# A Conformer-style layer: the merge's gates as hyperbolic tangents, and the convolution's input stored four blocks side by side

## What was changed

The merge's gates become tanh of half the argument, with `sigmoid(x) = (1 + tanh(x/2)) / 2`: VectorE forms `(t + 1) * y`, and the factor one half moves to the addition to `h`. The eight SiLUs of the first half move from the end of the branches into the merge's first step, those of the second half to its own first step, and the layer norm's VectorE work is spread over the steps. The order of TensorE's groups in the merge stays as it was. `a` lies in DRAM as two sets of four blocks, the four blocks' values of a token side by side; a half's four chunks are stored with one transfer and a stack is loaded with one (before: one store a chunk, four loads a stack). The channels of the convolution are reordered on the host to suit. In SBUF a stack now has the four blocks side by side too, so that the moving operand of the convolution's matmuls steps by 4 elements. The halo's temporaries get a ring of their own, two gates of the merge go to another ring, and the start loads the second tile earlier and normalises its chunks in pieces.

```diff
-    a_d = nc.dram_tensor("a", [DC, P, HALO + NH * TT], BF16, kind="Internal").ap()
+    a_d = nc.dram_tensor("a", [2, P, HALO + NH * TT, 4], BF16, kind="Internal").ap()
...
-    stack = sregb[:, 0:NSTACK * 4 * SCOLS].rearrange("p (r g n) -> p r g n", g=4, n=SCOLS)
+    stack = sregb[:, 0:NSTACK * 4 * SCOLS].rearrange("p (r n g) -> p r n g", g=4, n=SCOLS)
...
+def merge_steps(p):
+    return [(n, i, w) for i in range(4) for n in (2 * p, 2 * p + 1) for w in "ba"]
+def shifted(rows):
+    return bass.AP(tensor=rows.tensor, offset=rows.offset, ap=[[4, 4]] + [list(a) for a in rows.ap])
...
                         for q in range(8):
                             for g in range(4):
                                 m = pe.matmul(psum[b][32 * g:32 * g + 32, :], wc[:, 4 * cc + g, q, :],
-                                              stack[:, r % NSTACK, g, 4 * q:4 * q + TT], q == 0, q == 7)
+                                              stack[:, r % NSTACK, 4 * q:4 * q + TT, g], q == 0, q == 7)
...
         def act_glu(p):
+            waiting = None
             for iu in range(2):
                 for n in halves(p, True):
                     for c in range(4 * iu, 4 * iu + 4):
                         act_sig(n, "ag", "asig", V_BIN + 8, c, "a")
-                        if n != "H" and c > 4 * iu:
-                            act_store_a(n, c - 1)
+                        if c == 4 * iu + 1 and waiting is not None:
+                            act_store_a(*waiting)
...
+                act.dma_start(a_d[u, :, HALO + n * TT:HALO + (n + 1) * TT, :], am[:, n % 2, u]).then_inc(a_out[n % 2][u], (n, u))
...
         def act_stack(r):
-            for j in range(4):
-                act.dma_start(stack[32 * j:32 * j + 32, r % NSTACK, :, :],
-                              a_d[c, :, n * TT + 1 + j:n * TT + 1 + j + SCOLS].rearrange("(g p) t -> p g t", p=32)).then_inc(stack_in[r % NSTACK], (n, c, j))
+            rows = a_d[u, 32 * b:32 * b + 32, n * TT + 1:n * TT + 1 + SCOLS, :].rearrange("p t g -> p (t g)")
+            act.dma_start(stack[:, r % NSTACK], shifted(rows)).then_inc(stack_in[r % NSTACK], (n, c))
...
+        def act_gate(n, ps_name, label, bias, c):
+            out = gate_ring(n, label, c).open(act, (n, "mix", label, c), dve_step, (n, "mix", "merged", c))
+            out = gate_of(n, label, c, out)
+            act.wait_ge(group, (n, "mix", ps_name, c))
+            act.activation(out, ps_of(n, "mix", ps_name, c), AF.Tanh, bias=halfb[:, bias + c:bias + c + 1], scale=0.5).then_inc(
+                act_step, (n, "mix", label, c))
...
         def act_merge(p):
+            a, b = 2 * p, 2 * p + 1
+            for n, i, w in merge_steps(p):
...
+                if (n, i, w) == (a, 0, "b"):
+                    act_conv_out(a, (0, 1, 2, 3))
+                    act_gate(a, "gb", "gbs", 8, 0)
+                    act_conv_mean(b)
+                    act_conv_out(a, (4, 5))
+                    act_gate(a, "gb", "gbs", 8, 1)
+                    act_conv_out(a, (6, 7))
+                    act_conv_root(b)
+                    act_warm(AF.Silu)
...
+                if (n, i, w) == (b, 0, "b"):
+                    act_conv_out(b, range(DC))
...
+        def dve_gated(n, c, gate, branch, label):
+            t = gate_of(n, gate, c)
+            dve.wait_ge(act_step, (n, "mix", gate, c))
+            dve.wait_ge(group, (n, "mix", branch, c))
+            dve.scalar_tensor_tensor(t, t, 1.0, psum[bank[n, "mix", branch, c]][:, :], ALU.add, ALU.mult).then_inc(dve_step, (n, "mix", label, c))
...
+                if (n, i, w) == (a, 0, "b"):
+                    dve_conv_mean(b)
+                if (n, i, w) == (a, 0, "a"):
+                    dve_conv_norm(b, (0, 1))
+                    dve_conv_norm(b, (2, 3))
+                if (n, i, w) == (b, 0, "b"):
+                    dve_conv_norm(b, (4, 5))
+                    dve_conv_norm(b, (6, 7))
...
             sp_load_h(0)
-            sp.wait_ge(slot_cast[0], 0)
+            sp.wait_ge(group, (0, "ffn1", ("sum", 6)))
             sp_load_h(1)
```

More of the change, by code:

```diff
@@ L31 @@
 NSTACK = 4
+NTMPH = 4
 LATE = ()
@@ L242, in build_program @@
     warm = sb("warm", [P, 2], F32)
+    halfb = sb("halfb", [P, 16], F32)
     sqb = sb("sqb", [P, TT], BF16)
+    tmpH = sb("tmpH", [P, NTMPH, HALO], F32)
     tmpf = sb("tmpf", [P, NTMP, TT], F32)
@@ L334, in build_program @@
     xs_in = count("xs_in", 16)
-    a_out = [count("a_out%d" % i, 16) for i in range(16)]
+    a_out = [[count("a_out%d_%d" % (h, u), 16) for u in range(2)] for h in range(2)]
     stack_in = [count("stack_in%d" % i, 16) for i in range(NSTACK)]
-    landed = {k: count("landed_" + k, 16) for k in ("vecs", "vb", "prep", "xh", "mem", "ah")}
+    landed = {k: count("landed_" + k, 16) for k in ("vecs", "vb", "prep", "xh", "mem", "ah0", "ah1")}
     before = {}
@@ L350, in build_program, with gate_ring, gate_of @@
     slot_freed = {}
+    def gate_ring(n, label, c):
+        return sqs if n % 2 == 1 and label == "gbs" and c < 2 else tmps
+    def gate_of(n, label, c, i=None):
+        ring = gate_ring(n, label, c)
+        i = ring.at[n, "mix", label, c] if i is None else i
+        return (sqf if ring is sqs else tmpf)[:, i, :]
     def direct(n, what):
@@ L558, in pe_merge @@
         def pe_merge(p):
[L559 to L563, removed]
+            wb, wa = {}, {}
+            for n, i, w in merge_steps(p):
+                cs = (2 * i, 2 * i + 1)
+                if w == "b":
+                    if n == 2 * p:
+                        wb[i] = take(p, ("gb", i))
+                    for cc, c in enumerate(cs):
                         b = banks.open(pe, (n, "mix", "yb", c), dve_step, (n, "mix", "t2", c))
-                        pe_group(b, TT, (n, "mix", "yb", c), DC, lambda k: wb[:, k, cc * P:(cc + 1) * P], lambda k: vm[:, n % 2, k, :],
+                        pe_group(b, TT, (n, "mix", "yb", c), DC, lambda k: wb[i][:, k, cc * P:(cc + 1) * P], lambda k: vm[:, n % 2, k, :],
                                  lambda k: (dve_step, (n, "mix", "m", k)))
@@ L568, in pe_merge @@
                         b = banks.open(pe, (n, "mix", "gb", c), act_step, (n, "mix", "gbs", c))
-                        pe_group(b, TT, (n, "mix", "gb", c), DC, lambda k: wb[:, k, 256 + cc * P:256 + (cc + 1) * P],
+                        pe_group(b, TT, (n, "mix", "gb", c), DC, lambda k: wb[i][:, k, 256 + cc * P:256 + (cc + 1) * P],
                                  lambda k: xn_of(n)[:, k, :], None, late)
-                    for cc in range(2):
-                        c = 2 * i + cc
+                    if n == 2 * p + 1:
+                        drop(p, ("gb", i), (n, "mix", "gb", 2 * i + 1))
+                else:
+                    if n == 2 * p:
+                        wa[i] = take(p, ("ga", i))
+                    for cc, c in enumerate(cs):
                         b = banks.open(pe, (n, "mix", "ga", c), act_step, (n, "mix", "gas", c))
-                        pe_group(b, TT, (n, "mix", "ga", c), DC, lambda k: wa[:, k, 256 + cc * P:256 + (cc + 1) * P],
+                        pe_group(b, TT, (n, "mix", "ga", c), DC, lambda k: wa[i][:, k, 256 + cc * P:256 + (cc + 1) * P],
                                  lambda k: xn_of(n)[:, k, :])
-                    for cc in range(2):
-                        c = 2 * i + cc
+                    for cc, c in enumerate(cs):
                         b = banks.open(pe, (n, "mix", "ya", c), dve_step, (n, "mix", "t1", c))
-                        pe_group(b, TT, (n, "mix", "ya", c), DC, lambda k: wa[:, k, cc * P:(cc + 1) * P],
+                        pe_group(b, TT, (n, "mix", "ya", c), DC, lambda k: wa[i][:, k, cc * P:(cc + 1) * P],
                                  lambda k: caccb[:, n % 2, k, 0:TT], lambda k: (act_step, (n, "conv", "s", k)))
+                    if n == 2 * p + 1:
+                        drop(p, ("ga", i), (n, "mix", "ya", 2 * i + 1))
                     if p == 0 and i == 1 and n == 0:
                         pe_mem()
[L583 to L586, removed]
+                    if p == 0 and i in (1, 2) and n == 1:
+                        pe_kv("k" if i == 1 else "vv")
         def pe_out(p):
@@ L747, in act_start @@
             act.activation(sq_H, h_H, AF.Square).then_inc(act_step, ("H", "ffn1", "sq", 7))
+            act_root(1, "ffn1")
+            act_root("H", "ffn1")
         def act_ffn(p, t):
@@ L788, in act_sig @@
         def act_sig(n, ps_name, label, bias, c, free):
-            out = tmp_H if n == "H" else tmpf[:, tmps.open(act, (n, "mix", label, c), dve_step, (n, "mix", free, c)), :]
-            if n == "H" and c > 0:
-                act.wait_ge(dve_step, ("H", "mix", free, c - 1))
+            if n == "H":
+                out = tmpH[:, tmpHs.open(act, (n, "mix", label, c), dve_step, (n, "mix", free, c)), :]
+            else:
+                out = tmpf[:, tmps.open(act, (n, "mix", label, c), dve_step, (n, "mix", free, c)), :]
             act.wait_ge(group, (n, "mix", ps_name, c))
```

(125 more changed lines are left out.)

73 lines of the change are left out of this document (33 added, 40 removed).

## The computation

```python
h = h + 0.5 * swiglu(rms_norm(h, ffn1_norm), ffn1_w_gu, ffn1_w_down)
n = rms_norm(h, mix_norm)
p = n @ w_in + b_in
a_val, a_gate, b_u, b_v, g_a, g_b = split(p)          # 6 x 1024 columns
# branch A
a = a_val * sigmoid(a_gate)
a = causal_depthwise_conv(a, conv_w, conv_b)          # width 31
y_a = silu(layer_norm(a, conv_ln_g, conv_ln_b)) @ w_a_out
# branch B
v = layer_norm(gelu(b_v), sgu_ln_g, sgu_ln_b)         # then, by chunks of 128 tokens, in 4 groups:
y_b = (gelu(b_u) * (tril(sgu_w) @ v + sgu_b)) @ w_b_out
# merge
merged = sigmoid(g_a) * y_a + sigmoid(g_b) * y_b
h = h + merged @ w_out
h = h + memory_cross_attention(rms_norm(h), rms_norm(mem))
h = h + 0.5 * swiglu(rms_norm(h), ffn2_w_gu, ffn2_w_down)
y = rms_norm(h, final_norm)
```

## Baseline

| | before |
|---|---|
| median of 3 runs | 3401.96 us |
| profiled execution | 3421.33 us, span 3419.8 us (slowest core), the eight cores 3386.5 to 3419.8 us |
| TensorE busy | 3316.8 us, 97% of the span |
| VectorE busy | 1188.8 us, 35% |
| ScalarE busy | 1076.6 us, 31% |
| GpSimd busy | 534.7 us, 16% |
| ScalarE table loads | 117, 1.283 us each |
| loads of the stacks, ScalarE's queue | 256 of 135.0 KB, median 5.4 us from issue to landing |
| mean granted TensorE clock of the profiled core | 0.980 |

### Its profile

One profiled execution on the slowest core, in us unless ns is written; L12 is line 12 of the kernel. 1 busy time (PEld: TensorE's weight loads), 2 busy tenths in 40 slices (PEclk: granted clock), 3 DMA queues, 4 the chain that ended last, 5 costly groups with the idle time before them and its releaser, 6 DMA issues.

```text
span 3419.8 us, 48422 instructions; the slowest of 8 cores (3386.5 to 3419.8 us)
## 1 busy us (share of the span) xinstructions
PE 3316.8 (97%) x17631; PEld 1508.6 (44%) x17631; DVE 1188.8 (35%) x1902; ACT 1076.6 (31%) x1796; POOL 534.7 (16%) x471
## 2 busy tenths in 40 slices
PE   7999889999999999999999999999999999899998
PEld 2444335444444443444444444444444444344443
DVE  2113443542332245353142135535233224535322
ACT  3112363342121236253221124535312113625211
POOL 0002040222100204031120012112211010403101
PEclk8899899999999999999999999999999999999999
DMA  9547877576661244223243137222236124522211
GB/s 208 145 98 177 187 170 151 125 193 148 185 197 55 100 129 124 77 72 124 88 161 124 59 117 174 84 76 92 97 115 191 60 88 131 134 74 75 75 60 70
DMA packets 104231, 411.17 MB, mean 120 GB/s; under 512 B 12480, under 2 KB 53696, under 8 KB 72384
## 3 DMA queue, kind: packets, MB, share of 16 engines
q1 hardware_dynamic: 47376, 300.25, 25.1%
q0 software_dynamic: 9504, 63.97, 11.5%
q10 hardware_dynamic: 47120, 43.86, 5.9%
HBM read 386.99 MB, written 85.00 MB: 138 GB/s over the span
## 4 chain that ended last, share of the span: by engine, by line
PE 86%; DVE 4%; issue 3%; ACT 3%; DMA 2%; ACTq 1%; DVEq 0%; POOL 0%; POOLq 0%; SPq 0%
PE ps L86 85%; DVE sb_big L95 2%; ACTq L124 1%; ACT L92 1%; DVE sb_xnT L98 1%; DMA sb_sreg<-a 1%; ACT sb_tmpf L92 1%; DMA a<-sb_big 0%; DMA sb_hT<-x 0%; ACT root L92 0%; PE ps L89 0%; ACT sb_big L92 0%; DVE sb_bst L115 0%; DMA sb_wslots<-w 0%; PE root L86 0%
## 5 line engine op out<-in xcount | busy, mean ns | idle before, releaser
L86 PE MATMUL ps<-sb_xnT,sb_wslots 128*128 128x512 bf16 x8192 | 1840.3, 385 | 45.3 <-DVE sb_tmpf L95 24.7
L86 PEld LDWEIGHTS ps<-sb_xnT,sb_wslots 128*128 128x128 bf16 x8192 | 806.5, 99 | 1029.8 <-issue 149.9
L86 PE MATMUL ps<-sb_big,sb_wslots 128*128 128x512 bf16 (+1 forms) x5520 | 1087.4, 355 | 6.1 <-DVE sb_big L98 3.2
L86 PEld LDWEIGHTS ps<-sb_big,sb_wslots 128*128 128x128 bf16 x5520 | 493.3, 98 | 577.9 <-issue 10.2
L95 POOL TENSOR_TENSOR sb_accq<-sb_accq,sb_sqf 128x512 f32<-128x512 f32 x267 | 339.9, 1273 | 1829.0 <-ACT sb_sqf L92 1816.0
L95 DVE TENSOR_TENSOR sb_big<-ps,sb_tmpf 128x512 bf16<-128x512 f32 x416 | 287.0, 692 | 968.7 <-PE ps L86 887.5
L92 ACT ACTIVATE sb_tmpf<-ps 128x512 f32<-128x512 f32 x352 | 209.3, 597 | 891.7 <-PE ps L86 891.4
L92 ACT ACTIVATE sb_tmpf<-ps,sb_vecs 128x512 f32<-128x512 f32 x256 | 174.7, 688 | 397.7 <-PE ps L86 386.9
L92 ACT ACTIVATE sb_sqf<-sb_hT 128x512 f32<-128x512 f32 x215 | 135.3, 629 | 511.0 <-DVE sb_hT L98 403.2
L86 PE MATMUL ps<-sb_wslots,sb_xnT 128*128 128x512 bf16 x1024 | 229.8, 383 | 13.0 <-DVE sb_big L95 9.6
L98 DVE SCALAR_TENSOR_TENSOR sb_hT<-ps,sb_hT 128x512 f32<-128x512 f32 x128 | 88.4, 691 | 429.3 <-PE ps L86 429.3
(11 more groups left out here) (95 smaller groups left out, 1144.4 us busy)
## 6 DMA issues: line engine op xcount, KB each, us to landing
sb_wslots<-wscratch SPq DMA_DIRECT2D x138, 1024.0 KB, 4.8
sb_wslots<-w POOLq DMA_DIRECT2D x50, 1024.0 KB, 14.7
wscratch<-sb_wslots SPq DMA_DIRECT2D x46, 1024.0 KB, 11.7
sb_sreg<-a ACTq DMA_DIRECT2D x256, 135.0 KB, 5.4
sb_wslots<-wscratch SPq DMA_DIRECT2D x48, 704.0 KB, 4.0
sb_sreg<-x SPq DMA_DIRECT2D x12, 2048.0 KB, 11.5
sb_hT<-x SPq DMA_DIRECT2D x32, 512.0 KB, 7.5
y<-sb_hT SPq DMA_DIRECT2D x32, 512.0 KB, 9.9
```

The costliest lines, as they stand in the source:

```text
L86: return Ins(self.e and self.e.matmul(out, lhsT, rhs, start=start, stop=stop))
```

## Measured

New time over old: 1.0256, so slower.

| kernel | time, us | ratio to before (95% interval) |
|---|---|---|
| before | 3401.07 median of 4 | |
| after | 3488.46 median of 4 (3487.95 to 3489.96) | 1.0256 (1.0238 to 1.0274) |

The change makes the kernel 87 us slower. In some executions one or both dies were granted a clearly lower clock; the times in this document leave those out. The page of the profiled execution after (3489.96 us, span 3488.4 us) has these lines: engine totals, the slices' TensorE clock, the queue of ScalarE's transfers, and groups with their busy time, mean and idle time before them.

What follows compares the result with a forecast made beforehand. TensorE, busy 97% of the span, was taken to bound the kernel. 24 us from three later pairs, 10 us from the first and 2 us at the start made 36 us less: 3366 us, range 3340 to 3400.

Steps and rivals of the forecast that it cites:

- TensorE bounds the kernel: Whole kernel: TensorE is busy 97% of the span, so only its gaps and its own pace count.
- the strided read would probably keep its pace: Convolution's moving operand at every fourth element: four streams still run at once; the slower outcome had three chances in ten.
- at half pace, 1.9 us more each, at about 3490 us: Convolution, slower case: each of 64 groups takes 1.9 us more; within the three chances in ten for slower reads.
- whether four streams could still run side by side: Convolution, slower case: if not, a group takes 7.6 us, 5.7 us more in each of 64, kernel about 3730 us.
- each later pair's 12: TensorE's losses in a later pair's mixer and merge, about 12 us a pair; 8 us of each expected back.
- The 6.3 us gap: Later pair's mixer: TensorE idle 6.27 us while sigmoid's table is loaded and the gate and its product follow.
- SiLUs, which the prediction had named without a price: Later pairs: the second half's eight SiLUs now stand before its second gates and will cost some.
- the first pair gives 10 us and the start 2 us: First pair: about a third of its waits of 16.3 and 11.3 us returns, 10 us; the start gives 2 us.
- 16 stores and 64 loads a pair become 4 and 16: ScalarE's queue: fewer stores and loads a pair, listed among the change's gains without a size of its own.

Runs made afterwards that it cites:

- sweep: Kernel before with only the steps of moving operands changed: convolution chunks at 1, 2, 4 and 8, merge gates B at 4 and A at 8; 4013.92 us.

## Afterwards

### Why the prediction was wrong

The main cause of the measured outcome is the new read of the convolution's input at every fourth bf16 element. It halves the pace of those matmuls: 32 of them take 3.8 us where they took 1.91 us, and TensorE, which bounds the kernel, is busy with them for 266.5 us instead of 146.8 us. With four transfers a stack in both kernels, reading at unit step instead took the time from 3469.0 to 3368.3 us. (Where only the read goes back to unit step, the elements read belong to other blocks, so such a kernel does not compute the layer and serves for its time alone.)

- **That TensorE bounds the kernel: right.** It was busy 97% before and 98% after, and 120 us more work in the convolution became 101 us more time.
- **That the strided read would probably keep its pace: this is the step that failed.** I gave the slowdown three chances in ten and left it out of the sum. The reason I gave, that no row before shows a strided matmul operand, bore on both sides alike and was used only for one. The branch that it did name, "at half pace, 1.9 us more each, at about 3490 us", had the pace right: 1.9 us more a group. That its time came out too, 3488.5 us, is partly luck: the read alone cost 101 us of the 122 us that the branch adds, as smaller waits gave some of it back (in the second pair's mixer 5.6 us instead of 8.7 us), and about 19 us came from the one transfer a stack. Of its mechanism I had the wrong half: I asked whether four streams could still run side by side, and they do. In a sweep, dense matmuls with one stream were slowed at step 4 just the same, 3.78 us for 8 instead of 1.89 us.
- **That gates from the SiLU table and a spread normalisation give back about 8 us of each later pair's 12, 24 us in all: wrong in size.** With the new storage layout, but the convolution read at unit step and each stack loaded by four transfers, the three stretches from the second pair's convolution to the end were 1.6, 2.2 and 3.8 us shorter than before, 8 us in all. The 6.3 us gap is gone there too. But TensorE's waits in the second pair's mixer came to 8.7 us against 9.6 us before: 4.2 us for SiLUs, which the prediction had named without a price, and 3.6 us for gates. In the kernel after the change the same waits are 5.6 us.
- **That the first pair gives 10 us and the start 2 us: wrong in size the other way.** In the same kernel TensorE began the second pair's convolution 27 us earlier than before. So its total of 3368.3 us, 33 us less than before where 36 us was forecast, is two errors that cancel: luck and not a confirmed sum. With the old storage layout put back whole and the gates kept (3380.7 and 3385.8 us), that point came 10 us earlier than before and the later stretches gained 8 us in all. How the first pair's gain divides between fewer stores, the new order in DRAM and the new start was not tried. In the kernel after the change this gain is eaten up by the load of each stack, as the next point says.
- **That 16 stores and 64 loads a pair become 4 and 16: counted as a gain only, with no term for a cost.** The one transfer a stack delivers a stack every 5.2 us, and the trace shows a quarter of the 16 DMA engines at work while it sets the pace (ScalarE's queue took 24.5% of them, and they moved 102 GB/s). In the later pairs the strided read stretches a chunk to 5.8 us and hides this whole. With the read at unit step, which needs a stack every 3.9 us, TensorE waited 80.8 us for stacks and the kernel took 3459.6 us; splitting the load into four transfers of the same rows took the wait to 3.5 us and the time to 3368.3 us. With the strided read kept, that split was worth 19 us, all of it in the first pair: the longest that one load issue held ScalarE's queue fell from 21.8 to 1.9 us, and TensorE's longest waits for VectorE and for a stack, 10.2 and 10.1 us, both in the first pair, fell to 1.7 and 1.3 us.

VectorE's slower writes (1360 ns instead of 750 ns, 38 us in all) show no cost: they stayed in the kernel that took 3368.3 us. They were not undone alone.

In short: 3401 us, less about 33 us for the rest of the change, 27 us of it before the second pair's convolution, plus about 101 us for the strided read, plus about 19 us for the transfer that uses a quarter of the DMA engines, gives 3488 us.

### What to carry to other kernels

Before a layout is changed for the sake of the transfers, look at who reads it: on the engine that bounds the kernel an operand's step is a price per element, and here bf16 at step 4 cost a factor of two, at step 8 of almost four, at step 2 hardly anything. Merging transfers cost time here, as the merged one kept only a quarter of the DMA engines busy; look at the order of its dimensions, and in the trace at whether the DMA share sits flat at a simple fraction. And when undoing the suspect brings far less than its measured cost, look for a second limit just behind it, with a square of runs rather than single undoings. A total near the forecast proves no sum: compare stage by stage, as here, where 8 us came from where 24 were forecast, and 27 from where 12 were.

### What the runs showed of the hardware

- A matmul's time depends on the step of its moving bf16 operand: groups of 32 matmuls in four column blocks took 1.91, 2.07, 3.79 and 7.39 us at steps 1, 2, 4 and 8; 8 dense ones took 1.89 us at step 1 and 3.78 us at step 4. Four blocks ran side by side at all four steps.
- While such slow reads ran back to back, the granted clock fell although TensorE was busy without a gap. In the sweep, from 1513 to 1520 us, with 9 matmuls in 7 us, the row (columns: window, its length, busy time of PE, PEld, DVE, ACT, POOL, granted clock, DMA share, GB/s) reads

```profile
1513.00:1520.00 7.00, 7.00 (x9) 1.02 (x8) 7.00 (x12) 0.69 (x1) 0.00 (x0) 0.50 0.01 2
```

That is a granted clock of 0.50, the lower level of 1.2 GHz, in a stretch before which TensorE had not stood idle. But the matmuls at step 8 did not slow down with it. Another such stretch of the same run, first its clock and then the weight loads, one for each matmul:

```profile
629.50:633.50 4.00, 4.00 (x5) 0.47 (x4) 0.69 (x1) 0.58 (x1) 0.00 (x0) 1.00 0.96 180
634.50:643.50 9.00, 9.00 (x11) 1.28 (x10) 0.00 (x0) 0.69 (x1) 0.00 (x0) 0.50 0.46 190
...
630.92 0.12 PEld L86 LDWEIGHTS ps<-sb_xnT,sb_wslots 128*128 128x128 bf16 x1 [0.78 <-issue]
631.82 0.12 PEld L86 LDWEIGHTS ps<-sb_xnT,sb_wslots 128*128 128x128 bf16 x1 [0.78 <-issue]
...
636.32 0.13 PEld L86 LDWEIGHTS ps<-sb_xnT,sb_wslots 128*128 128x128 bf16 x1 [0.77 <-issue]
637.22 0.13 PEld L86 LDWEIGHTS ps<-sb_xnT,sb_wslots 128*128 128x128 bf16 x1 [0.77 <-issue]
```

The distance is 0.90 us at either level. What the lower clock costs shows in the unit-step groups behind: 24 matmuls at 1551.10 us took 7.45 us, where three groups at full clock take 3 x 1.89 = 5.7 us.
- A 540 KB load with 4 as its outermost dimension kept the DMA engines busy for a share of 0.26 and landed once every 5.2 us; the same rows as four transfers of 135 KB landed within 3.3 to 4.7 us each (medians of two kernels).
- VectorE's write of 512 bf16 to every fourth element took 1360 ns against 750 ns to neighbouring ones, from the same kinds of operands.
